# Experts' results written to memory row by row by an indirect DMA and added in the last turn, in place of scatter products in each turn

## What was changed

In turns 1 to 8 no scatter product is taken. The results of experts 1 to 7 and, at the head of turn 8, what stands as the eighth write (turn t writes the result of turn t-1; turn 1 writes zeros to a spare row) go out of PSUM scaled, in f32, into `y_row`, and GpSimd writes the 128 rows to memory (`y_d`) with an indirect DMA. A token has one row for its first expert and one for its second; the row numbers come out of the product that brings the token weights, from a second column. In turn 8 four pieces of 128 rows are read back and VectorE adds them to `res` after chunks 5 and 9. `y_d` is set to zero by four DMAs at the start. The result of expert 8, and of further turns, still goes by scatter. The loops over turns run to 7, and turn 8 stands in the program by itself. Three groups of loads share semaphores with others.

```diff
+        slotx = sbuf("slotx", [MT, 2, TURNS + 1])
+        combx, rowx = slotx[:, :, 0, :], slotx[:, :, 1, :]
...
# GpSimd
-            pool.memset(scat[:].bitcast(F32), 0.0).then_inc(s["scat_sb"], 1)
+            pool.memset(row_i[:].bitcast(F32), 0.0)
             pool.memset(w_slot[:], 0.0).then_inc(s["w_ok"], 1)
+            pstep(pool.memset(got, 0.0))
+            for piece in y_pieces:
+                pool.dma_start(piece, got).then_inc(s["rows_out"], 16)
...
+            def put_back(i):
+                pool.dma_start(y_rowf if i % 2 else y_back, y_pieces[i]).then_inc(s["back_in"], 16)
...
             for turn in range(1, 1 + NE):
+                pool.wait_ge(s["y_row_ok"], turn)
+                pool.indirect_dma_start(y_d, bass.IndirectOffsetOnAxis(row_i[:], 0), y_rowf, None
+                                        ).then_inc(s["y_out"], 16)
+                if turn == NE:
+                    pool.wait_ge(s["y_out"], 16 * NE)
+                    put_back(0)
+                    put_back(1)
                 fetch(turn)
+            for i in range(2):
+                pool.wait_ge(s["back_ok"], i + 1)
+                put_back(2 + i)
...
# TensorE
-            def expert_pe(turn):
+            def expert_pe(turn, late_put=False, late_end=False):
                 def turn_weights():
+                    if late_end:
+                        for m in range(MT):
+                            pe.transpose(ps[:, 2, m * P:(m + 1) * P], pgc[:, m, :], ident[:])
                     for m in range(MT):
-                        pe.transpose(ps[:, 2, m * P:(m + 1) * P], pgc[:, m, :], ident[:])
-                    for m in range(MT):
-                        mm = pe.matmul(ps[:, 2, MT * P:MT * P + 1], pgc[:, m, :], combx[:, m, bass.ds(turn, 1)],
+                        mm = pe.matmul(ps[:, 2, MT * P:MT * P + 2], pgc[:, m, :], slotx[:, m, :, bass.ds(turn, 1)],
                                        start=m == 0, stop=m == MT - 1)
...
                 def number_rows():
-                    pe.wait_ge(s["acc_ok"], 4 * turn + 4)
+                    if late_put:
+                        pe.wait_ge(s["acc_ok"], 4 * (turn - NE) + 4)
...
+                def put_rows():
+                    if late_put:
+                        scatter(turn)
+                    else:
+                        pe.wait_ge(s["y_row_ok"], turn)
...
-            with pe.Fori(1, 1 + NE) as turn:
+            with pe.Fori(1, NE) as turn:
                 expert_pe(turn)
+            expert_pe(NE, False, True)
...
# ScalarE
+            def put_row(turn):
+                act.wait_ge(s["w_ok"], turn)
+                act.wait_ge(s["down_ok"], turn * NCH)
+                act.activation(y_row[:], ps[:, 0:2, :], ACT.Copy, scale=w_slot[:]).then_inc(s["y_row_ok"], 1)
...
+            def expert_act(turn, late_put=False, late_end=False):
...
                 act.wait_ge(s["scat_ps"], turn)
-                act.copy(scat[:].rearrange("z m n -> z (m n)"), ps[:, 2, 0:MT * P]).then_inc(s["scat_sb"], 1)
+                if late_end:
+                    act.copy(scat[:].rearrange("z m n -> z (m n)"), ps[:, 2, 0:MT * P]).then_inc(s["scat_sb"], 1)
+                else:
+                    act.wait_ge(s["y_out"], 16 * turn)
+                    act.copy(row_i[:], ps[:, 2, MT * P + 1:MT * P + 2])
...
# VectorE
             tokens_hot(1)
+            ts(rowx[:, :, 1:1 + NE], m2, float(SEQ), 1.0, MUL, ADD)
+            tt(rowx[:, :, 1:1 + NE], rowx[:, :, 1:1 + NE], tok_i[:].unsqueeze(2).to_broadcast([P, MT, NE]), ADD)
             ts(many, ps[:, 7, 2 * NE:3 * NE], float(P), None, ALU.is_gt)
             dve.wait_ge(s["hot_ok"], 1)
             dve.sem_inc(s["route_ok"], 1)
...
+            def add_back(i):
+                dve.wait_ge(s["back_in"], 32 * (i // 2 + 1))
+                if i == 0:
+                    dve.wait_ge(s["acc_ok"], 4)
+                step(dve.tensor_tensor(res[:, i % MT], res[:, i % MT], y_rowf if i % 2 else y_back, ADD))
+                dve.sem_inc(s["back_ok"], 1)
...
+            def expert_dve(turn, late_put=False, add_rows=False):
                 def after_chunk(c):
-                    if 1 <= c <= 4:
+                    if add_rows and c in (5, 9):
+                        add_back(0 if c == 5 else 2)
+                        add_back(1 if c == 5 else 3)
+                    if late_put and 1 <= c <= 4:
                         add_outputs(turn, (c - 1) // 2, (c - 1) % 2)
...
-                swiglu_dve(dve, turn, lambda: put_low(turn), lambda: tokens_low(turn + 1), after_chunk)
+                swiglu_dve(dve, turn, (lambda: put_low(turn)) if late_put else (lambda: None),
+                           lambda: tokens_low(turn + 1), after_chunk)
```

More of the change, by code:

```diff
@@ L136, in build @@
         comb = sbuf("comb", [MT, NE])
-        posx, selx, combx = (sbuf(n, [MT, TURNS + 1]) for n in ("posx", "selx", "combx"))
+        posx, selx = (sbuf(n, [MT, TURNS + 1]) for n in ("posx", "selx"))
+        slotx = sbuf("slotx", [MT, 2, TURNS + 1])
+        combx, rowx = slotx[:, :, 0, :], slotx[:, :, 1, :]
         over = sbuf("over", [6, NE])
@@ L153, in build @@
         got_i = sbuf("got_i", [1], U32)
+        row_i = sbuf("row_i", [1], U32)
+        y_back = mem[:, R * ITEM + 2 * PER * ITEM + 2 * KT * P + D:][:, 0:D]
+        y_row = nc.alloc_sbuf_tensor_at("y_row", [P, 2, D // 2], F32, offset=xT_base + 24 * P)
+        y_rowf = y_row[:].rearrange("z a b -> z (a b)")
         y_hi = nc.alloc_sbuf_tensor_at("y_hi", [P, 2, D // 2], F32R, offset=xT_base + 24 * P)
@@ L260, in build @@
         xs_d = dram("xs_d", (SEQ, D))
+        y_d = dram("y_d", (1 + 2 * SEQ, D))
+        y_pieces = [y_d[1 + i * P:1 + (i + 1) * P, :] for i in range(2 * MT)]
         w1_d = dram("w1_d", (KT, P, 16 * P))
@@ L263, in build @@
         t_d = dram("t_d", (KT, P, 8 * P))
-        names = """const_in x_in win_in0 win_in1 win_in2 win_in3 ident_in wout_in lamdt_in s5_in eye_in
+        names = """const_in x_in win_in0 win_in1 win_in2 win_in3 ident_in wout_in lamdt_in s5_in
             dve_step pool_step
-            p1_ok p2_ok w1_early w1_bt w1_ok p1t_ps p1t_sb q_out q0_in bt0_in q_in0 q_in1 bt_in c_in0 c_in1 bz_in0 bz_in1 c_ps
+            p1_ok p2_ok w1_early w1_bt w1_ok p1t_ps p1t_sb q_out b0_in q_in0 q_in1 bt_in c_in0 c_in1 bz_in0 bz_in1 c_ps
             w2_out kgen_ps kext_sb s5_w2 s5_kx w1_out t_out
@@ L278, in build @@
             s_sb fix_ok sr_ok y_ps y_g yt_ps yt_sb
-            idx_ps got_ok got_in xs_out
+            idx_ps got_ok got_in rows_out y_row_ok y_out back_in back_ok
             rt_ps gap_ok gap_exp w_ok over_ok pos_ok out_sent wk_used""".split()
@@ L331, in _ @@
                              ).then_inc(s[f"win_in{n}"], 16)
-            sp.dma_start(wr_sb[:].rearrange("z k e -> z (k e)"), a["w_router"]).then_inc(s["eye_in"], 16)
+            sp.dma_start(wr_sb[:].rearrange("z k e -> z (k e)"), a["w_router"]).then_inc(s["const_in"], 16)
             for dst, n in ((iota8, "iota8"), (iotaP, "iotaP"), (tri, "tri"), (tok_i, "tok_i")):
-                sp.dma_start(dst[:], a[n]).then_inc(s["eye_in"], 16)
-            sp.dma_start(pick[:].rearrange("z a b n -> z (a b n)"), a["pick"]).then_inc(s["eye_in"], 16)
+                sp.dma_start(dst[:], a[n]).then_inc(s["const_in"], 16)
+            sp.dma_start(pick[:].rearrange("z a b n -> z (a b n)"), a["pick"]).then_inc(s["const_in"], 16)
             for dst, n in ((sguT.rearrange("z a b -> z (a b)"), "sguT"), (sgub, "sgub"),
@@ L351, in _ @@
             sp.wait_ge(s["p2_ok"], 1)
-            sp.dma_start(w1q[1].rearrange("z a b c -> z (a b c)"), q_of(0)).then_inc(s["q0_in"], 16)
-            sp.dma_start(w1q[0].rearrange("z a b c -> z (a b c)"), a["s5_bt"][0]).then_inc(s["bt0_in"], 16)
+            sp.dma_start(w1q[1].rearrange("z a b c -> z (a b c)"), q_of(0)).then_inc(s["b0_in"], 16)
+            sp.dma_start(w1q[0].rearrange("z a b c -> z (a b c)"), a["s5_bt"][0]).then_inc(s["b0_in"], 16)
             sp.wait_ge(s["proj_ps"], 8)
@@ L508, in store_w1 @@
                 pool.dma_start(w1_d[k], q.rearrange("z a b c -> z (a b c)")).then_inc(s["w1_out"], 16)
-            pool.wait_ge(s["q0_in"], 16)
-            pool.wait_ge(s["bt0_in"], 16)
+            pool.wait_ge(s["b0_in"], 32)
             w1_pool(w1q[1], w1q[0], early_t)
@@ L561, in _ @@
             ln_params(3)
-            pool.dma_start(xs_d.rearrange("(m p) d -> p m d", p=P), x_tok[:]).then_inc(s["xs_out"], 16)
+            pool.dma_start(xs_d.rearrange("(m p) d -> p m d", p=P), x_tok[:]).then_inc(s["rows_out"], 16)
             for m in range(MT):
@@ L601, in fetch @@
                                         ).then_inc(s["got_in"], 16)
-            pool.wait_ge(s["xs_out"], 16)
+            def put_back(i):
+                pool.dma_start(y_rowf if i % 2 else y_back, y_pieces[i]).then_inc(s["back_in"], 16)
+            pool.wait_ge(s["rows_out"], 16 + 16 * 2 * MT)
             for turn in range(1, 1 + NE):
```

(60 more changed lines are left out.)

## The computation

```python
def moe_swiglu(x, router_w, w_gate, w_up, w_down):
    t = x.reshape(-1, D)                                  # 256 x 1024
    top_val, top_idx = lax.top_k(jnp.dot(t, router_w), 2) # 8 experts
    top_w = jax.nn.softmax(top_val, axis=-1)
    combine = jnp.einsum('tk,tke->te', top_w, jax.nn.one_hot(top_idx, 8))
    out = jnp.zeros_like(t)
    for e in range(8):                                    # weights 1024 x 2816, 1024 x 2816, 2816 x 1024
        out = out + combine[:, e:e + 1] * swiglu(t, w_gate[e], w_up[e], w_down[e])
    return out
# then x = layer_norm(ALPHA * x + out)
```

## Where the time went without the edit

| what | value |
| --- | --- |
| median of 3 runs | 1361.12 us (1360.73 to 1362.43) |
| the profiled execution, its own time | 1356.44 us |
| its span in the trace | 1354.6 us |
| mean granted clock of TensorE | 0.94 |
| TensorE busy | 1223.2 us (90%) |
| VectorE busy | 1123.2 us (83%) |
| ScalarE busy | 754.1 us (56%) |
| GpSimd busy | 137.1 us (10%) |
| HBM read, written | 386.62 MB, 24.64 MB |

### Profiler output for the unedited kernel

One profiled execution on the slowest core, in us unless ns is written; L12 is line 12 of the kernel. 1 busy time (PEld: TensorE's weight loads), 2 busy tenths in 40 slices (PEclk: granted clock), 3 DMA queues, 4 the chain that ended last, 5 costly groups with the idle time before them and its releaser, 6 DMA issues.

```text
span 1354.6 us, 18527 instructions
## 1 busy us (share of the span) xinstructions
PE 1223.2 (90%) x6682; PEld 976.8 (72%) x6682; DVE 1123.2 (83%) x1161; ACT 754.1 (56%) x752; POOL 137.1 (10%) x157
## 2 busy tenths in 40 slices
PE   7957799999567695999999999999999999999994
PEld 4533577778457584788888888888888888888883
DVE  7865899997638756698998998998999998998986
ACT  1350333342123344577777777777777677777772
POOL 0144600000050002700000000000000000000000
PEclk9989899999756696899999999999999999999997
DMA  8376698989688654399899899999898998998950
GB/s 301 77 279 158 250 336 283 289 338 305 224 333 339 285 188 184 117 372 378 345 374 377 332 372 363 362 366 368 350 377 343 368 380 347 364 382 330 371 221 32
DMA packets 74934, 411.90 MB, mean 304 GB/s; under 512 B 8968, under 2 KB 22024, under 8 KB 29320
## 3 DMA queue, kind: packets, MB, share of 16 engines
q1 hardware_dynamic: 68248, 378.78, 72.2%
q0 software_dynamic: 6640, 32.51, 7.9%
HBM read 386.62 MB, written 24.64 MB: 304 GB/s over the span
## 4 chain that ended last, share of the span: by engine, by line
PE 71%; DVE 18%; DMA 5%; issue 3%; ACT 2%; SPq 1%; DVEq 0%; ACTq 0%
PE ps L616 20%; PE ps L618 19%; PE ps L617 19%; DVE mem L1367 8%; DVE ffn_wl L1623 3%; PE ps L769 3%; PE ps L875 2%; DMA mem<-in_ffn_w 2%; PE ps L635 2%; SPq L405 1%; DVE res L1374 1%; DVE sg L1367 1%; DMA mem<-in_s_bt 1%; PE ps L975 1%; DMA t_d<-mem 1%
## 5 line engine op out<-in xcount | busy, mean ns | idle before, releaser
L706 DVE TENSOR_TENSOR wl<-mem,wh 128x2048 fp32r<-128x2048 f32 x266 | 609.3, 2293 | 77.7 <-ACT wh L675 75.8
L675 ACT CAST wh<-mem 128x2048 fp32r<-128x2048 f32 x266 | 508.8, 1913 | 134.9 <-PE ps L618 134.7
L616 PE MATMUL ps<-wh,xl 128*128 128x512 f32 x712 | 286.1, 402 | 1.4 <-DVE xl L1629 1.4
L618 PE MATMUL ps<-wh,xh 128*128 128x512 f32 x712 | 278.6, 391 | 0.0
L617 PE MATMUL ps<-wl,xh 128*128 128x512 f32 x712 | 278.1, 391 | 0.0
L618 PEld LDWEIGHTS ps<-wh,xh 128*128 128x128 f32 x712 | 134.0, 188 | 29.0
L616 PEld LDWEIGHTS ps<-wh,xl 128*128 128x128 f32 x712 | 134.1, 188 | 27.0 <-DVE xl L1629 1.6
L617 PEld LDWEIGHTS ps<-wl,xh 128*128 128x128 f32 x712 | 134.4, 189 | 25.5
L616 PE MATMUL ps<-wh,hTl 128*128 128x512 f32 x352 | 137.7, 391 | 0.0
L618 PE MATMUL ps<-wh,hTh 128*128 128x512 f32 x352 | 137.3, 390 | 0.0
L617 PE MATMUL ps<-wl,hTh 128*128 128x512 f32 x352 | 137.0, 389 | 0.0
(11 more groups left out here) (252 smaller groups left out, 1541.4 us busy)
## 6 DMA issues: line engine op xcount, KB each, us to landing
mem<-in_moe_w SPq DMA_DIRECT2D x266, 1024.0 KB, 6.8
mem<-in_ffn_w SPq DMA_DIRECT2D x33, 1024.0 KB, 8.7
w_d<-mem SPq DMA_DIRECT2D x8, 1152.0 KB, 7.2
mem<-w_d SPq DMA_DIRECT2D x8, 1152.0 KB, 8.0
w_d<-mem POOLq DMA_DIRECT2D x8, 1024.0 KB, 8.4
mem<-w_d SPq DMA_DIRECT2D x8, 1024.0 KB, 8.7
mem<-in_glu_w SPq DMA_DIRECT2D x8, 1024.0 KB, 12.7
mem<-q_d POOLq DMA_DIRECT2D x7, 1024.0 KB, 15.4
```

The costliest lines, as they stand in the source:

```text
L616: pe.matmul(o, ll, rh, start=start, stop=False)
L618: return pe.matmul(o, lh, rh, start=False, stop=stop)
L675: act.copy(wh[:, j, :], ring[:, slot, :]).then_inc(s["gu_hi" if j < 2 else "dn_hi"], 1)
L706: dve.tensor_tensor(wl[:, j, :], ring[:, slot, :], wh[:, j, :].bitcast(F32), ALU.subtract).then_inc(s["gu_lo" if j < 2 else "dn_lo"], 1)
```

## Timing with the edit

The edit saved 0.75% of the run time.

The kernel after the change takes 1347.93 us (median of 4 runs, 1346.78 to 1350.16) against 1360.92 us (4 runs, 1359.05 to 1362.43). The ratio is 0.9925, with a 95% interval from 0.990 to 0.995: it is faster by 0.5 to 1.0%. The profiled execution took 1350.16 us, its span is 1348.3 us.

The account below looks back on a forecast made before the run. The prediction took TensorE to bound the expert stage. Gains of 12.8 us (scatter products) and 1.4 us (transposes), less 3.2 us of costs, made 11 us, hence 1350 us, 8 in 10 between 1345 and 1357.

Parts of the forecast that it names:

- two transposes: On TensorE in seven of the turns: a pair leaves each, counted at 0.2 us, 1.4 us gained in all.
- the four adds in turn 8: VectorE adds of 1024 columns: some 5.4 us in two bursts, of which 2 us was let reach TensorE.
- Products: Eight of nine scatter passes leave TensorE at 1.85 us each, 14.8 us; 12.8 us remain after the waits.
- a wait of some 0.25 us: At each turn's head TensorE waits for the low half hT before the down product, 2 us lost in all.
- The signal that ends the routing: Ahead of the expert stage: two short VectorE steps delay this signal, costing about 0.5 us.
- Unrolled code for turn 8: Turn eight standing in the program as unrolled code was to cost about 0.7 us.
- The rival to the forecast: Row writes disturb the weight stream; TensorE waits 2 us or more per turn, ending near 1367 us; chance of slower 0.05.

## Review

### Why the prediction was right

The forecast was 1350 us, 1345 to 1357, faster. The kernel took 1347.93 us, from 1360.92. The main cause is what the forecast named: TensorE bounds the expert stage, and the change takes eight products of 512 columns out of each of eight turns, and two transposes out of seven of them. Two terms of the sum did not come out as put: the four adds in turn 8 cost TensorE 5.3 us in place of 2, and a difference of the clock in turn 1, worth 1.5 us, which the forecast did not have, made up for part of it. With eight such products put back in turns 1 to 7 alone, the kernel took 1359.65 us and its turns 96.6 us in place of 95.1; with the five VectorE passes of a turn put back instead (taking out the low half, and four adds) it took 1347.60 us and its turns 95.3.

- Products: 1.85 us a turn, less a wait of some 0.25 us that they had hidden (for the low half of hT, which VectorE makes for the down product), plus 0.2 us of transposes that go too, 1.8 us a turn in all. This was right: turns 2 to 7 went from 96.9 to 95.1 us. The wait came out at 0.32 us, the transposes at 0.23 us.
- Turn 1 gained more, 98.7 to 95.2 us. In the trace of before, TensorE's granted clock is 0.91 in the first 20 us of it, in that of after 1.00: behind a wait of 1.94 us for h (the hidden values of a chunk) the products start 0.43 us apart before the change and 0.23 us apart after it. About 1.5 us of the gain in this pair of traces is thus the clock, and luck. A wait of 1.9 us stands there in the traces of all five kernels (before, after and the three with one thing altered), and only in that of before did the clock fall behind it; there is one trace of before, and why it fell there is not shown.
- The signal that ends the routing and lets the expert stage begin was to come 0.5 us later by two small VectorE steps. From the last normalisation pass to the first gather product it went from 18.2 to 18.7 us.
- The step that was mis-sized: four adds in turn 8, 5.4 us of VectorE in two bursts, "of which I let 2 us reach TensorE". They measure 1.22 us each, 4.9 us in all, less than assumed, but more reached TensorE: turn 8 took 100.6 us against 95.1 in the others, 5.5 us, of which 0.23 us is the pair of transposes that stays in it. The burst after chunk 5 met four one-hot passes (VectorE's work for the gather of the next tokens), so VectorE was 3.7 us away from the chain that feeds TensorE. TensorE waited 2.6 us for h, then lost 1.6 us at a lower clock, and waited 0.8 us at the second burst. With one add after each of chunks 3, 4, 7 and 8 in place of two after chunks 5 and 9, turn 8 took 96.7 us. The loss at the lower clock does not always come: in the kernel with the VectorE passes put back, the same wait of 2.6 us left the clock at 1.00, and turn 8 took 99.0 us.
- Unrolled code for turn 8, put at 0.7 us, shows in no run: with the adds spread, turn 8 has 1.6 us over the others, and the pair of transposes (0.23 us) and two places where h comes late behind an add (by the starts of the products about 0.8 us each) already make more than that.
- The rival to the forecast, that writing rows disturbs the stream of weights, did not come about. The DMA share rose from 0.92 to 0.95, the view of TensorE's waits lists none between 1130 and 1226 us, and the 1.8 us by which the turns shrank leave no room for 2 us more of waiting. A kernel without the row writes was not tried.

In the traces the expert stage is 10.3 us shorter, where the forecast had 11 to 12: 10.6 us from turns 2 to 7, 3.5 from turn 1, less 3.8 in turn 8. The clock adds about 1.5 us to the gain of turn 1 and takes about 1.6 us from that of turn 8, so in this pair of traces it cancels by chance. The medians differ by 13.0 us; the interval of the ratio, 0.5 to 1.0%, is 7 to 14 us and holds both. What the medians add to the 10.3 us can't be told from the stages ahead, whose length differs by several us from run to run.

### What to carry to other kernels

Where one engine is busy throughout a stage, count what leaves that engine, and subtract what the removed work had covered: here a wait of 0.32 us under products of 1.85 us. Work that moves to an engine with 10% to spare is better spread: four adds that fill 4.9 us cost 5.3 us in two bursts (3.7 us where the clock stayed up) and 1.4 us or so one at a time. Where runs differ by more than the effect, compare the period of a loop in the traces, and look first whether the granted clock is the same in both.

### What the runs showed of the hardware

In turn 8 of the kernel after the change, behind a wait of 2.63 us, TensorE's products of 512 columns started 0.43 us apart in place of 0.227 us, eight times in a row, and the granted clock of that 10 us stretch is 0.83: the engine had fallen to the lower of its two levels, 1.2 in place of 2.4 GHz, though it had been busy all of the 10 us up to 1276 us. With the eight products put back, the same wait (2.62 us) was followed by the same (0.83). With the VectorE passes put back, the same wait (2.63 us) left the clock at 1.00 and the products 0.227 us apart. A wait of 1.9 us just ahead of turn 1 stands in the traces of all five kernels; the clock fell behind it in that of the kernel before alone. Two waits of 0.2 us, with the adds spread, left the clock at 1.00. So of eight waits of 1.9 to 2.6 us three were followed by the lower level, which cost another 1.5 to 1.6 us where it was measured (turn 1 before, turn 8 after); what decides it is not shown.

The Trainium skill, page "TensorE: Matmul & The Clock Gate", section "Wait — 56ns, not 53.3ns?", puts the distance of two starts at 512 columns at 426.7 ns cold and 215.7 ns warm. The trace agrees with the first (0.43 us); for the second it shows 0.227 us in this kernel, where each product has a weight load of 0.19 us of its own, and the measurement decides.

An indirect DMA that writes 128 rows of 4 KB to memory beside the weight stream landed 6.5 to 8.6 us after its issue, and took GpSimd 1.18 us, in the view of the row numbers' tile:

```profile
L619 POOL DMA_INDIRECT y_d<-y_row,row_i x8: 1171/1182/2688, 585.7 to 1227.2; - x8
...
DMA to landing us min/median/max: 6.5/7.3/8.6
```

The gather of as many rows took GpSimd 2.57 us and landed after 10.7 us (medians). With 95 us to each turn, TensorE waited for neither; only GpSimd itself waited, 6.1 us in turn 8, for the last write to land before it read the rows back.
